# Turning the gated unit's output behind the latent projections, with ScalarE alone copying

**Profiler page.** The page is one execution under the profiler, slowest core; times in us unless marked ns, Lnnn a source line. Parts: engine busy times, 40 slices in busy tenths (PEclk is TensorE's granted clock), DMA queues, the critical chain, the costliest instruction groups (busy, mean ns, idle before and its releaser), DMA issues. The chain is left out here.

```text
span 3842.4 us, 41468 instructions
## 1 busy us (share of the span) xinstructions
PE 3383.7 (88%) x16325; PEld 2401.9 (63%) x16325; DVE 1606.6 (42%) x2630; ACT 1125.8 (29%) x1860; POOL 606.0 (16%) x444
## 2 busy tenths in 40 slices
PE   5999776877767999789999799999799889988999
PEld 3666663222225865447887688888585457877887
DVE  2336643001114635563433433334564563444445
ACT  3113521111123235443222321221234444323222
POOL 1000000000003243123220100000345223410000
PEclk8999787899988989899999899999899999999999
DMA  7883035999976210002112312212521002224232
GB/s 271 331 324 144 3 136 212 428 428 428 428 328 194 62 25 11 9 36 85 55 55 88 118 58 66 66 56 88 161 73 35 9 37 99 86 107 145 88 99 88
DMA packets 162104, 533.98 MB, mean 139 GB/s; under 512 B 11916, under 2 KB 67076, under 8 KB 138892
## 3 DMA queue, kind: packets, MB, share of 16 engines
q1 hardware_dynamic: 139196, 401.22, 28.0%
q0 software_dynamic: 16256, 92.05, 6.8%
q10 hardware_dynamic: 6480, 38.34, 2.5%
HBM read 488.82 MB, written 42.76 MB: 138 GB/s over the span
## 5 line engine op out<-in xcount | busy, mean ns | idle before, releaser
L2999 PE MATMUL ps<-hT_hi,w_hi 128*128 128x512 f32 (+1 forms) x768 | 275.8, 359 | 16.6 <-DVE w_lo L2056 16.6
L2999 PE MATMUL ps<-hT_hi,w_lo 128*128 128x512 f32 (+1 forms) x768 | 275.9, 359 | 0.0
L2999 PE MATMUL ps<-hT_lo,w_hi 128*128 128x512 f32 (+1 forms) x768 | 275.4, 359 | 0.0
L3005 PE MATMUL ps<-w_hi,h_lo 128*128 128x512 f32 x640 | 253.7, 396 | 0.0
L3005 PE MATMUL ps<-w_hi,h_hi 128*128 128x512 f32 x640 | 253.7, 396 | 0.0
L3005 PE MATMUL ps<-w_lo,h_hi 128*128 128x512 f32 x640 | 253.6, 396 | 0.0
L2060 PE MATMUL ps<-wp_hi,hT_hi 128*128 128x512 f32 (+2 forms) x608 | 224.3, 369 | 28.4 <-DVE wp_lo L2056 22.3
L2277 PE MATMUL ps<-Z 64*128 64x256 f32 (+3 forms) x576 | 201.8, 548 | 28.3 <-DVE small L2419 11.8
L2062 PE MATMUL ps<-wp_hi,hm_lo 128*128 128x512 f32 (+2 forms) x608 | 222.1, 365 | 0.0
L2061 PE MATMUL ps<-wp_lo,hT_hi 128*128 128x512 f32 (+2 forms) x608 | 222.0, 365 | 0.0
L3022 ACT ACTIVATE w_hi<-ring 128x2048 fp32r<-128x2048 f32 x62 | 118.4, 1909 | 326.7 <-PE ps L3005 326.7
(11 more groups left out here) (473 smaller groups left out, 6666.6 us busy)
## 6 DMA issues: line engine op xcount, KB each, us to landing
pj<-in_expert_w_up_dram SPq DMA_DIRECT2D x32, 2048.0 KB, 23.6
pj<-in_expert_w_down_dram SPq DMA_DIRECT2D x32, 2048.0 KB, 19.7
ring<-in_expert_w_gate_dram SPq DMA_DIRECT2D x32, 2048.0 KB, 15.3
ring<-in_ffn_w_dram SPq DMA_DIRECT2D x64, 1024.0 KB, 5.2
ring<-in_w_in_dram SPq DMA_DIRECT2D x58, 1024.0 KB, 5.3
Z<-in_w_mod_dram POOLq DMA_DIRECT2D x24, 2048.0 KB, 8.2
Z<-in_w_ada_dram POOLq DMA_DIRECT2D x8, 2048.0 KB, 8.9
ring<-in_w_out_dram SPq DMA_DIRECT2D x12, 1024.0 KB, 10.6
```

The source lines that it names most:

```text
L2999: last = nc.tensor.matmul(bank(i % 8, c1 - c0), W[a][:, k, :], r[:, k, c0:c1], start=(k == 0 and r is hhk and a == 0), stop=(k == KT - 1 a ...
L3005: last = nc.tensor.matmul(bank(i % 8), H1[hb % 2][a][:, k, P * what:P * what + P], W[b][:, k, :], start=(k == 0 and a == b), stop=(k == 3 ...
```

**Timings so far.**

| | before |
|---|---|
| time, median of 3 runs (range) | 3835.26 us (3833.34 to 3836.09) |
| the profiled execution: its time / its span | 3844.27 us / 3842.4 us |
| mean granted TensorE clock | 0.939 |
| TensorE matmuls busy | 3383.7 us (88%) |
| VectorE busy | 1606.6 us (42%) |
| ScalarE busy | 1125.8 us (29%) |
| GpSimd busy | 606.0 us (16%) |
| stretch from the first transpose of a latent vector to the first transpose of the latent attention, layer 0 | 1539.68 to 1583.48 us |
| the same, layer 1 | 3022.03 to 3055.73 us |

**Task.**

```python
y_gm = spatial_gating(gelu(cols(p, OFF_GM_U, GM_WIDTH)), gelu(cols(p, OFF_GM_V, GM_WIDTH)), ...)
q_mla = mla_queries(cols(p, OFF_MLA_CQ, MLA_Q_RANK), mla_cq_gain[i], mla_w_uq[i], mla_q_gain[i], rope)
k_mla, v_mla = mla_keys_values(cols(p, OFF_MLA_CKV, MLA_KV_RANK), ..., mla_w_ukv[i], mla_k_gain[i], rope)
y_mla = merge_heads(dense_attention(q_mla, ...))
y = g[..., 0, :] * (y_na @ na_w_o) + g[..., 1, :] * (y_gm @ gm_w_o) + g[..., 2, :] * (y_mla @ mla_w_o)
```

**Change tried.** In each layer of block 2 the transposes of the gated unit's output leave the stage of the latent vectors' transposes. TensorE now issues them in the next stage, behind the last product of the latent projections, once ScalarE has emptied all banks. ScalarE makes all of the copies (six in layer 0, four in layer 1), behind the square root of the query norms; VectorE makes none. The shape of each transpose and copy is as before.

```diff
--- before.py
+++ after.py
@@ -2526,6 +2526,22 @@
                         last = nc.scalar.activation(dst, b, ACT.Copy) if who == "a" else nc.vector.tensor_copy(dst, b)
                     last.then_inc(EV[who], 1)
 
+        def plan_gu(n, l):
+            return Plan(n, "a" * len(TQ[l]))
+
+        def pe_gu(pe, n, l):
+            p = plan_gu(n, l)
+            for i, t in enumerate(TQ[l]):
+                for k in range(4):
+                    last = nc.tensor.transpose(bank(i)[:, P * k:P * k + P], gu_src(k, t), ident)
+                last.then_inc(mm_done, 1)
+
+        def act_gu(act, n, l):
+            p = plan_gu(n, l)
+            for i, t in enumerate(TQ[l]):
+                act.wait_ge(mm_done, p.done(i))
+                act.activation(gu_dst(0, t), bank(i).rearrange("p (k n) -> p k n", k=4), ACT.Copy).then_inc(evac_a, 1)
+
         gu_src = lambda k, t: pjt[:, t, GU + P * k:GU + P * k + P]
         gu_dst = lambda k0, t: pjt[:, t, GU:GU + 512].rearrange("p (k n) -> p k n", k=4)
 
@@ -3108,9 +3124,9 @@
             Pairs(n, na_spec(l))
             plan_gm(n, l)
             plan_t(n, cqkv_pairs(l))
-            plan_turn(n, 4, TQ[l])
             sp_lin(sp, n, rel, I["mla_w_ukv_2"][l], BUKV)
             sp_lin(sp, n, rel, I["mla_w_uq_2"][l], BUQ(l))
+            plan_gu(n, l)
             A = Pairs(n, mla_spec(l))
             sp.wait_ge(t_done, A.t0 + A.last_prep + 1)
             sp.dma_start(hT[:, 0:4608], hTd[:, 0:4608]).then_inc(unspill[0], 16)
@@ -3162,13 +3178,12 @@
             pe_gm(pe, n, l)
             fence(pe, n)
             pe_t(pe, n, cqkv_pairs(l))
-            pe.wait_ge(evac_a, n["a"])
-            pe.wait_ge(evac_v, n["v"])
-            pe_turn(pe, n, 4, TQ[l], gu_src)
             fence(pe, n)
             pe_lin(pe, n, BUKV, kv_lhs)
             pe.wait_ge(evac_a, n["a"])
             pe_lin(pe, n, BUQ(l), q_lhs)
+            pe.wait_ge(evac_a, n["a"])
+            pe_gu(pe, n, l)
             fence(pe, n)
             pe_pairs(pe, n, mla_spec(l))
             fence(pe, n)
@@ -3195,9 +3210,9 @@
             act_gm(act, n, l)
             fence(act, n)
             each_t(act, n, "a", cqkv_pairs(l))
-            each_turn(act, n, "a", 4, TQ[l], gu_dst)
             fence(act, n)
             act_mla(act, n, l)
+            act_gu(act, n, l)
             fence(act, n)
             act_pairs(act, n, mla_spec(l))
             fence(act, n)
@@ -3223,9 +3238,9 @@
             dve_gm(dve, n, l)
             fence(dve, n)
             each_t(dve, n, "v", cqkv_pairs(l))
-            each_turn(dve, n, "v", 4, TQ[l], gu_dst)
             fence(dve, n)
             dve_mla(dve, n, l)
+            plan_gu(n, l)
             fence(dve, n)
             dve_pairs(dve, n, mla_spec(l))
             fence(dve, n)
```

**Outcome.** Run time stayed within half a per cent, down by 0.14%.

| | before | after |
|---|---|---|
| time, median of 19 runs (range) | 3836.23 us (3828.40 to 3840.62) | 3831.82 us (3826.47 to 3837.30) |
| ratio after / before | | 0.9986, 95% interval 0.9980 to 0.9993 |
| the profiled execution: time / span | 3844.27 / 3842.4 us | 3828.53 / 3826.7 us |
| mean granted TensorE clock | 0.939 | 0.942 |

The ratio is a gain of 5.4 us (2.7 to 7.7); the medians themselves lie 4.4 us apart. Gains with an interval are all taken from the ratio in this text. The two profiled executions lie 15.7 us apart, almost three times that, so a difference between their traces may not be read as the effect of the change before it is known which part of it repeats.

What follows compares the result with a forecast made beforehand. Each barrier-closed stage was taken to cost what its last engine needs. 8.21 us removed, less 1.7 us for the clock, leaves 6.5; with 0.8 us for a held clock, 7.3 us less: 3828.0 us, range 3823.5 to 3831.5.

Steps and rivals of the forecast that it cites:

- the transposes and copies added behind the latent projections: Behind each layer's latent projections, while VectorE alone works: the added work costs nothing, ending about a microsecond before VectorE in layer 0.
- 8.21 us leave the chain: Turn's old place, from its start to the first latent projection: 5.45 us in layer 0 and 2.76 us in layer 1 go.
- the clock takes 1.7 us back: Layer 0's projections move into a 3.40 us stretch at 1.2 GHz and lose about half of it, leaving 6.5 us.
- the clock may hold at the opening of the attention: Stage after the projections: TensorE busy later may keep 2.4 GHz, 3 us per layer, one chance in four each, counted 0.8 us.
- The strongest way to the other side: Projections of both layers fall to 1.2 GHz, 26 us of TensorE work at half pace in one, about 3850 us; slower 0.04.

**Why the prediction was right, and which of its terms were off.**

The main cause of the gain: a turn (the transposes of the gated unit's output and their copies) that stood alone in its stage, at a price of 3.7 us in layer 0 and 2.8 us in layer 1, now runs while VectorE is finishing the first pair of heads, which sets the end of its stage. The changed kernel is 5.4 us faster (2.7 to 7.7; 6.1 us when timed again, 2.7 to 9.6). With the turn left out altogether the kernel was 7.3 us faster than before (3.8 to 10.4), and with the turn made five times in its old place it was 21.9 us slower, 5.5 us a turn (4.2 to 6.8). All of these agree with one price, 6.5 us: in the trace of the kernel with five turns, one follows the other at 3.69 us in layer 0 and 2.81 us in layer 1. The forecast was 7.3 us less, 3828.0 us; 5.4 us was measured. As a time, 3831.8 us lies 0.3 us above the range of 3823.5 to 3831.5, with before itself 1.0 us above its earlier median; taken off that earlier median, 5.4 us give 3829.9 us. So the way and the mechanism were right. The forecast of 7.3 us is a third above the measured 5.4 us, but still inside both intervals of the changed kernel.

- That the transposes and copies added behind the latent projections would cost nothing: right. From the first projection to the attention it is 34.38 us in layer 0 before and after, 28.31 us in layer 1, and the same with the turn left out. ScalarE's last copy ended 1.98 us ahead of VectorE; about a microsecond had been forecast.
- That 8.21 us leave the chain, the turn's stretch in both layers: mis-sized. The 5.45 us of layer 0 were read in an execution in which the turn ran at 1.2 GHz (24 transposes in 4.62 us). In a second trace of the same program, and in two more kernels with the turn there, they took 2.81 us; in that second trace the stretch was 3.64 us and layer 1's 2.77 us, 6.4 us together.
- That the clock takes 1.7 us back in the projections of layer 0: a matter of the execution. In one trace of the changed kernel they ran at 2.4 GHz throughout, 10.57 us; in the other they began at 1.2 GHz and took 12.65 us, 2.1 us more. As a correction of the 8.21 us it was sound, for both describe one and the same slow stretch: 8.2 less 1.7 is the 6.5 us that the price turned out to be. But the slow stretch did not stay where it was and fall on the projections in the first trace of the changed kernel, as the forecast had it.
- That the clock may hold at the opening of the attention, counted at 0.8 us: this term lifts the forecast from 6.5 to 7.3 us, and it is not settled. As it was put, one chance in four of 3 us in each of two layers, it comes to 1.5 us and not to 0.8. The opening is the stretch from the attention's first transpose to the last transposes of its second pair of heads in layer 0, and to the first of the third pair in layer 1. Both traces of the changed kernel had shorter openings in both layers (40.66 and 41.63 us against 43.1 to 44.6 us in layer 0; 49.38 and 48.41 us against 51.6 to 52.8 us in layer 1). About 2 us of each lie in the first eight products of queries and keys: 2.82 to 2.85 us in all four openings of the changed kernel, at 2.4 GHz, and 4.66 us or more in the twelve of the other six traces, which began them at 1.2 GHz. But with the same transposes added behind the projections and the turn kept, the openings took 43.10 and 52.41 us and the ratio to before was 0.9994 (0.9984 to 1.0005). With the copies shared with VectorE, and the turn in its new place, the openings were long too (43.91 and 52.01 us). So what holds the clock there in the changed kernel alone is not shown. And 6.5 us of price with 6 us of openings would be 12 us, more than either interval of the changed kernel admits. Part was given back in code that the change does not touch: the windows of before and after at the start of the last layer's output projection are

```profile
3408.22:3414.22 6.00, 6.00 (x20) 4.84 (x21) 2.29 (x1) 1.91 (x1) 0.00 (x0) 0.77 1.08 445
```

  in the kernel before, and

```profile
3390.28:3396.28 6.00, 6.00 (x14) 4.76 (x15) 2.29 (x1) 1.91 (x1) 0.00 (x0) 0.50 1.06 434
```

  in the changed one: 14 matmuls in 6 us at 1.2 GHz where 20 had been made. This part repeats. In the three traces with one turn in the old place (before, twice, and with the transposes added) the projection made its first six matmuls at 1.2 GHz, and the kernel took 434.2 to 434.4 us from its start to the end. In the five others (the changed kernel twice, the copies shared, the turn left out, the turn five times) it was twelve or thirteen matmuls and 436.1 to 436.4 us. So the changed kernel pays back 2 us there; why the clock rises later is not shown. Taken off the 12 us this still leaves more than was measured, and the untouched stretch between the layers scatters too much to say where the rest went. Whether the clock's share of the whole is on average a gain or nothing stays open.
- The strongest way to the other side, the projections of a layer at 1.2 GHz and a time near 3850 us, did not come: of the two layers in two traces, only the first 24 products of layer 0 in the second trace were slow, for 2.1 us.

The difference of the spans, 15.7 us, is thus about 6.5 us of removed work and some 9 us by which the clock and the untouched stretches moved, and that part does not repeat as a whole: the two traces of the changed kernel differ by 5.3 us, the two of before by 7.7 us.

**What to carry to other kernels.**

Work that stands alone between two barriers costs its whole length, and the same work under another engine's tail costs nothing, provided that the engine which does it is not the one with the tail: with the copies shared, VectorE's came on top, 3.0 us in the trace. Before a stretch of a trace is put into a sum, look at its clock, and look at the same operation elsewhere: here 16 transposes in 1.94 us in the other layer said that 24 can take 2.9 us and not 4.62. For a gain of 0.15%, one pair of traces shows where the work went and not how much it brought.

**What the runs showed of the hardware.**

- The granted clock differs between executions of one program at one place. The 18 transposes of the latent vectors of layer 0, with the same work ahead of them in every kernel here, took 2.18 to 3.85 us in eight traces; the turn behind them 4.62 us in one and 2.81 us in three. The Trainium skill, in "TensorE: Matmul & The Clock Gate", section "What's actually happening", has the monitor behind the clock run freely, not started by the kernel, so that the point of change depends on its phase. In layer 0 the traces agree with it: 4.62 us and 2.81 us for the turn are two executions of one program.
- At another place the change of clock went with the kernel in all eight traces. The last layer's output projection began with six matmuls at 1.2 GHz in the three traces with one turn in the old place, and with twelve or thirteen in the five others; from its start to the end these took 2 us longer.
- The untouched stretch between the two layers, 1390 us long, ranged from 1388.1 to 1397.2 us over eight traces, and differed by 6.6 us between the two of before and by 5.9 us between the two of the changed kernel. That is as much as the whole effect.
- Copies of one engine from PSUM overlap in the trace: six ScalarE copies of 0.60 us took 3.02 us in a row, three VectorE copies of 0.68 us took 1.88 us.
